# A layer step on one Trainium2 core: where the per-layer embedding products are done, and how the routing plan is computed

## What was changed

The Ple products of tiles 0 to 3 are done in the routing plan: two tiles ahead of the count product and two between the rank product and the token product. Their input and weights are loaded and split in the last round of the mixer loop, ScalarE takes the squares and copies the products out, and the multiplication by the norm's row is done tile by tile at the end. Tiles 4 to 8 stay behind the experts, and all of them precede the first transposes; the tiles are finished in another order. Residual rows are loaded to a region that is free when the last expert product is done. The plan's constants are made earlier by GpSimd, the plan's casts come after the one-hot matrices, the block number of a slot is found by rounding, and the token of a slot is used without a copy for the first block. The halves of the transposed rows are handed on separately. The last expert's place for weight splits takes the first half of the gate weights, then the Ple weights, then the rest.

```diff
+        NW = 4
+        LATE = list(range(NW, TILES))
+        LATE_BANKS = [2, 4, 0, 6, 4]
+        assert len(LATE) == len(LATE_BANKS)
+        G_ORDER = [NW, NW + 1, NW + 2, NT] + list(range(NW + 3, NT)) + list(range(NW))
+        RE_ORDER = LATE + list(range(NW))
...
+            def window_ple(t):
+
+                if t == 0:
+                    pe.wait_ge(s("p_split"), 3)
+                    pe.wait_ge(s("h_ready"), 2 * TILES)
+                elif t >= 2:
+                    pe.wait_ge(s("en_ready"), 2 * t - 2)
+                for half in range(2):
+                    last = product3(bank[(6, 3)[t % 2] + half][:, :], lambda k: pw_hi[:, k * TW + t * P:k * TW + (t + 1) * P],
+                                    lambda k: pw_lo[:, k * TW + t * P:k * TW + (t + 1) * P],
+                                    lambda k: wple_w_hi[:, k, half * BANK:(half + 1) * BANK],
+                                    lambda k: wple_w_lo[:, k, half * BANK:(half + 1) * BANK], range(PC))
+                last.then_inc(s("ple_done"), 1)
+
+            window_ple(0)
+            window_ple(1)
...
+            window_ple(2)
+            window_ple(3)
...
             total1 = pe.snap(blocks_in_all(pe) + 1)
-            pe.wait_ge(s("xT_ready"), total1)
-            for t in range(TILES):
-                if t == TILES - 3:
-                    h_transposes(0)
-                ple(t)
+            pe.wait_ge(s("xT_ready"), pe.snap(2 * total1 + 1))
+            for m in range(len(LATE)):
+                ple(m)
+            h_transposes(0)
...
+                if n == TILES:
+                    dve.wait_ge(s("p_high"), 1)
+                    lo(pw_lo, pw_in, pw_hi).then_inc(s("p_split"), 1)
+                    dve.wait_ge(s("p_high"), 2)
+                    lo(wple_w_lo[:, 0, :], wple_w[:, 0, :], wple_w_hi[:, 0, :]).then_inc(s("p_split"), 1)
...
-            dve.wait_ge(s("iota_ready"), 1)
-            step(V.tensor_scalar(R["order"], R["iota"][:, 0:NG], -1.0, float(NG), ALU.mult, ALU.add))
...
-            bigt = R["big"][:, 0:C * (BLOCKS - 1)].rearrange("p (c b) -> p c b", c=C)
-            step(V.tensor_tensor(bigt, bc(R["pos"], P, C, BLOCKS - 1), R["first"][:, 1:BLOCKS].unsqueeze(1).to_broadcast([P, C, BLOCKS - 1]), ALU.is_ge))
-            step(V.tensor_reduce(R["blk"], bigt, AX.X, ALU.add))
+            step(V.tensor_scalar(R["blk"], R["pos"], 1.0 / P, (1.0 - P) / (2 * P), ALU.mult, ALU.add))
+            step(V.tensor_scalar(R["blk"], R["blk"], ROUND, -ROUND, ALU.add, ALU.add))
...
-            for q in range(2):
-                V.tensor_tensor(hs[:, q * TILES:(q + 1) * TILES], bc(R["mod"][:, q * TILES:(q + 1) * TILES], P, TILES, P),
-                                R["iota"].unsqueeze(1).to_broadcast([P, TILES, P]), ALU.is_equal).then_inc(s("hot_ready"), 1)
+            for at, end in HOT:
+                V.tensor_tensor(hs[:, at:end], bc(R["mod"][:, at:end], P, end - at, P),
+                                R["iota"].unsqueeze(1).to_broadcast([P, end - at, P]), ALU.is_equal).then_inc(s("hot_ready"), 1)
+            own.did(V.tensor_scalar(plan_u[:, 2 * NE:], R["end"][:, NE - 1:NE], -1.0, float(BLOCKS), ALU.mult, ALU.add))
+            own.did(V.tensor_copy(plan_u[:, 0:NE], R["first_b"]))
+            own.did(V.tensor_copy(slots_u.rearrange("p q t -> p (q t)"), R["pos"]))
+            own.wait()
+            V.tensor_copy(plan_u[:, NE:2 * NE], R["cnt"]).then_inc(s("plan_ready"), 1)
...
+            def final_first(k):
+
+                q = k + (PC if k >= KC // 2 else 0)
+                dve.wait_ge(s("w_high"), STEPS * NE + q + 1)
+                V.scalar_tensor_tensor(out=gu_lo[:, k, :, 0:HE], in0=raw_gu[0][:, k, :, :], scalar=gain(NE, k),
+                                       in1=gu_hi[:, k, :, 0:HE].bitcast(F32), op0=ALU.mult, op1=ALU.subtract).then_inc(s("w_split"), 1)
...
-                dve.wait_ge(s("xh_ready"), n)
-                own.did(lo(xl[:, 0:4].rearrange("p k t -> p (k t)"), bank[0][:, :], xh[:, 0:4].rearrange("p k t -> p (k t)")))
+                dve.wait_ge(s("xh_ready"), dve.snap(2 * n - 1) if not isinstance(n, int) else 2 * n - 1)
+                lo(xl[:, 0:4].rearrange("p k t -> p (k t)"), bank[0][:, :], xh[:, 0:4].rearrange("p k t -> p (k t)")).then_inc(s("xT_ready"), 1)
+                dve.wait_ge(s("xh_ready"), dve.snap(2 * n) if not isinstance(n, int) else 2 * n)
                 lo(xl[:, 4:8].rearrange("p k t -> p (k t)"), bank[1][:, :], xh[:, 4:8].rearrange("p k t -> p (k t)")).then_inc(s("xT_ready"), 1)
...
+            dve.wait_ge(s("ple_done"), NW)
...
+                if t < NW:
+                    own.did(V.tensor_tensor(en[t], en[t], ple_row, ALU.mult))
...
+            def window_en(t):
+
+                act.wait_ge(s("ple_done"), t + 1)
+                if t == 0:
+                    act.wait_ge(s("finalp_done"), 1)
+                    act.wait_ge(s("out_stored"), 32)
+                    act.wait_ge(s("h_ready"), 2 * TILES)
+                for half in range(2):
+                    cs = slice(half * BANK, (half + 1) * BANK)
+                    if t + half > 0:
+                        act.wait_ge(s("sse_ready"), 2 * t + half)
+                    A.activation(junk_e[:, cs], bank[(6, 3)[t % 2] + half][:, :], ACT.Square, accum_out=sse[:, half, t:t + 1]).then_inc(s("sse_ready"), 1)
+                    A.activation(en[t][:, cs], bank[(6, 3)[t % 2] + half][:, :], ACT.Copy).then_inc(s("en_ready"), 1)
...
+            window_en(0)
...
-            for part in SPLITS:
+            for part in ("A0", "A1"):
+                split(0, part)
+            window_en(2)
+            window_en(3)
+            act.wait_ge(s("sse_ready"), 2 * NW)
+            for part in ("B", "D0", "D1"):
                 split(0, part)
             b_xT(1)
...
             dve.wait_ge(s("lg_ready"), TILES)
-            dve.wait_ge(s("out_done"), 2 * TILES)
+            dve.wait_ge(s("iota_ready"), 1)
...
+            def plan_consts():
+
+                pool.wait_ge(s("yoff_done"), SN)
+                own.did(G.iota(R["iota"], [[1, P]], base=0, channel_multiplier=0, allow_small_or_imprecise_dtypes=True))
+                own.did(G.iota(R["order"], [[-1, NG]], base=NG, channel_multiplier=0, allow_small_or_imprecise_dtypes=True))
...
+                if n == SN + 2:
+                    plan_consts()
...
+            sp.wait_ge(s("down_done"), total)
+            for t in range(3):
+                h_load(t)
             sp.wait_ge(s("y_stored"), sp.snap(16 * total + 16))
             sp.sem_inc(s("blocks_over"), 1)
             sp.wait_ge(s("w_split"), STEPS * NE + 2 * KC + PC)
-            for t in range(3):
-                h_load(t)
+            sp.dma_start(fin_row, i["norm_final"].partition_broadcast(P)).then_inc(s("fin_loaded"), 16)
...
-        hx = [rows_at(f"hx{n}", H2 + 4 * D * n) for n in range(3)]
+        hx = [rows_at(f"hx{n}", DH + 4 * D * n) for n in range(3)]
```

More of the change, by code:

```diff
@@ L29 @@
 EPS = 1e-6
+ROUND = 1.5 * 2.0 ** 23
 class Own:
@@ L265, in build @@
+        wple_w_hi, wple_w_lo = (v(placed(f"wple_w_{q}", R0 + 4 * GU + n * 4 * PC * D, PC * D, F32R), "p (k n) -> p k n", k=PC)
+                                for n, q in enumerate(("hi", "lo")))
+        assert RF <= GU // 2 and W1 + 4 * PC * D + 8 * PC * TW <= R0 + 4 * GU
+        DH = SLOT[0] + 4 * GU
+        a_hi, a_lo = ([v(placed(f"a_{q}{n}", at + 4 * D * j, D, F32R), "p (k t) -> p k t", k=KC) for n, at in enumerate((B1, H2))]
                       for j, q in enumerate(("hi", "lo")))
@@ L272, in build @@
         yout = [rows_at(f"yout{n}", H1 + 4 * D * n) for n in range(2)]
-        en = [rows_at(f"en{t}", SLOT[0] + 4 * GU + 4 * D * t if t < DC else R0 + 4 * GU + 4 * D * (t - DC) if t < 2 * DC else H1 + 8 * D)
-              for t in range(TILES)]
-        assert TILES == 2 * DC + 1
+        en = [rows_at(f"en{t}", 4 * D * t if t < NW else R0 + 4 * GU + 4 * D * (t - NW) if t < NT else H1 + 8 * D) for t in range(TILES)]
+        assert NT - NW <= DC
         gu_hi, gu_lo = (w[:, 0:GU].rearrange("p (k w n) -> p k w n", k=KC, w=2) for w in (w_hi, w_lo))
@@ L320, in build @@
                         ("hot", 2 * TILES * NE), ("tmp", 2 * TILES * NE), ("rank", TILES * NE), ("vec", 6 * TILES),
-                        ("cnt", NE), ("base", NE), ("end", NE), ("big", max(NE * MAXB, 2 * TILES * (BLOCKS - 1))), ("upto", NE * NE),
-                        ("iota", P), ("first", BLOCKS), ("order", NG), ("tok", TILES), ("blk", 2 * TILES), ("mod", 2 * TILES),
-                        ("pos", 2 * TILES), ("valid", TILES)):
+                        ("cnt", NE), ("first_b", NE), ("base", NE), ("end", NE), ("blk", 2 * TILES), ("mod", 2 * TILES), ("pos", 2 * TILES)):
+            R[name] = carve(w)
+        R["big"] = R["tmp"][:, 0:NE * MAXB]
+        carve = carver(work_c, WC)
+        for name, w in (("upto", NE * NE), ("iota", P), ("first", BLOCKS), ("order", NG), ("tok", TILES), ("valid", TILES)):
             R[name] = carve(w)
@@ L507, in _ @@
```

(154 more changed lines are left out.)

92 lines of the change are left out of this document (40 added, 52 removed).

## The computation

```python
def decoder_layer(h, p_i, ...):
    ...
    h = h + jnp.concatenate([y_ssd, y_gm], axis=-1) @ w_out
    h = h + hierarchical_moe(rms_norm(h, norm_ffn), w_router_group, b_router_group,
                             w_router_expert, b_router_expert, w_gate, w_up, w_down)
    e = rms_norm(p_i.astype(h.dtype) @ w_ple, norm_ple)          # 256 -> 1024
    gate = jax.nn.sigmoid(rms_norm(h, norm_pg) @ w_pg)           # 1024 -> 1024
    h = h + gate * e
    return h, new_conv, new_ssm.astype(ssm_state.dtype), v

def trunk(...):
    ...
    y = rms_norm(h, norm_final)

def hierarchical_moe(m, ...):
    ...
    _, g_sel = lax.top_k(lg, TOP_K_GROUP)            # 1 group of 4
    top_v, top_i = lax.top_k(le_g, TOP_K_EXPERT)     # 2 experts of its 4
    ...
    for e in range(N_EXPERTS):
        hid = jax.nn.silu(t @ w_gate[e]) * (t @ w_up[e])
        y = y + comb[:, e:e + 1] * (hid @ w_down[e])
```

## Baseline

| | |
|---|---|
| median of 3 runs | 1115.55 us (1115.17 to 1120.45) |
| span of the profiled execution (no separate time of it is given) | 1113.1 us |
| TensorE busy | 1045.5 us (94%) |
| VectorE busy | 693.7 us (62%) |
| ScalarE busy | 504.7 us (45%) |
| GpSimd busy | 188.5 us (17%) |
| mean granted TensorE clock | 0.980 |
| routing plan: from the last logits to the first expert product | 473.6 to 507.1 us |

### Profiler output for the unedited kernel

The page is one execution under the profiler, slowest core; times in us unless marked ns, Lnnn a source line. Parts: engine busy times, 40 slices in busy tenths (PEclk is TensorE's granted clock), DMA queues, the critical chain, the costliest instruction groups (busy, mean ns, idle before and its releaser), DMA issues.

```text
span 1113.1 us, 17532 instructions
## 1 busy us (share of the span) xinstructions
PE 1045.5 (94%) x6217; PEld 901.5 (81%) x6218; DVE 693.7 (62%) x1123; ACT 504.7 (45%) x873; POOL 188.5 (17%) x336
## 2 busy tenths in 40 slices
PE   7999999999899999838999999999999999999896
PEld 5877799986676788727988998898899999878685
DVE  4432575822867666175689468999945753676664
ACT  6733222033111121252678357887835662554332
POOL 2611000100111222210010000001000000065541
PEclk9999999999999999958999999999999999999999
DMA  8993400222412452247599566999956744142431
GB/s 331 278 275 74 158 16 1 77 80 99 140 68 80 168 201 76 102 143 276 190 383 363 215 262 252 359 364 387 359 212 254 266 172 160 44 170 91 163 144 57
DMA packets 71704, 209.02 MB, mean 188 GB/s; under 512 B 10863, under 2 KB 36079, under 8 KB 58730
## 3 DMA queue, kind: packets, MB, share of 16 engines
q1 hardware_dynamic: 61546, 174.02, 44.0%
q0 software_dynamic: 6512, 21.77, 5.5%
q10 hardware_dynamic: 3600, 12.62, 2.8%
HBM read 169.74 MB, written 38.65 MB: 187 GB/s over the span
## 4 chain that ended last, share of the span: by engine, by line
PE 80%; DVE 10%; issue 4%; ACT 3%; DMA 1%; DVEq 1%; POOL 1%; ACTq 0%; POOLq 0%; another core or an unknown queue 0%
PE bank L605 14%; PE bank L607 13%; PE bank L606 13%; PE bank L599 4%; PE bank L630 4%; PE bank L632 4%; PE bank L631 4%; PE bank L701 3%; PE bank L702 3%; PE bank L703 3%; PE bank L852 2%; PE bank L854 2%; PE bank L853 2%; DVE w_lo L1545 2%; PE bank L593 2%
## 5 line engine op out<-in xcount | busy, mean ns | idle before, releaser
L605 PE MATMUL bank<-w_hi,xh 128*128 128x256 f32 x768 | 220.4, 287 | 2.7 <-DVE xl L1054 2.7
L606 PE MATMUL bank<-w_lo,xh 128*128 128x256 f32 x768 | 218.1, 284 | 0.0
L607 PE MATMUL bank<-w_hi,xl 128*128 128x256 f32 x768 | 218.0, 284 | 0.0
L1545 DVE SCALAR_TENSOR_TENSOR w_lo<-raw_gu,cols,w_hi 128x512 fp32r<-128x512 f32 x264 | 177.9, 746 | 7.8 <-ACT w_hi L1941 6.2
L1941 ACT ACTIVATE w_hi<-raw_gu,cols 128x512 fp32r<-128x512 f32 x264 | 165.4, 711 | 21.6 <-PE bank L607 16.4
L605 PEld LDWEIGHTS bank<-w_hi,xh 128*128 128x128 f32 x768 | 148.0, 193 | 5.4 <-issue 3.1
L606 PEld LDWEIGHTS bank<-w_lo,xh 128*128 128x128 f32 x768 | 148.2, 193 | 0.5
L607 PEld LDWEIGHTS bank<-w_hi,xl 128*128 128x128 f32 x768 | 148.1, 193 | 0.0
L605 PE MATMUL bank<-w_hi,hid_hi 128*128 128x512 f32 x192 | 80.6, 420 | 12.0 <-DVE hid_lo L1054 11.9
L2238 POOL COPY index_u<-token_u 128x1 uint32 (+1 forms) x25 | 8.1, 326 | 426.3 <-PE bank L599 404.5
L607 PE MATMUL bank<-w_hi,hid_lo 128*128 128x512 f32 x192 | 75.3, 392 | 0.0
(11 more groups left out here) (373 smaller groups left out, 2161.0 us busy)
## 6 DMA issues: line engine op xcount, KB each, us to landing
raw_gu<-in_w_gate_up SPq DMA_DIRECT2D x64, 1024.0 KB, 4.9
raw_d<-in_w_down_rows SPq DMA_DIRECT2D x32, 1024.0 KB, 6.7
y_rows<-yb ACTq DMA_DIRECT2D x24, 512.0 KB, 6.4
raw_w<-in_w_in_blocks SPq DMA_DIRECT2D x20, 512.0 KB, 6.5
y_rows<-ones SPq DMA_DIRECT2D x16, 512.0 KB, 6.7
xr<-in_x_prompt_t SPq DMA_DIRECT2D x8, 512.0 KB, 9.2
xst<-in_x_prompt SPq DMA_DIRECT2D x8, 512.0 KB, 10.0
raw_o<-in_w_out SPq DMA_DIRECT2D x8, 512.0 KB, 3.5
```

Of the source, the lines that this page charges most:

```text
L605: nc.tensor.matmul(out, lh(k), rh(k), start=(k == 0), stop=False)
L606: nc.tensor.matmul(out, lh(k), rl(k), start=False, stop=False)
L607: last = nc.tensor.matmul(out, ll(k), rh(k), start=False, stop=(k == (K or len(ks)) - 1))
L1545: ins = V.scalar_tensor_tensor(out=gu_lo[:, k, :, cols_], in0=raw_gu[q // KC][:, k, :, :], scalar=gain(e, k), in1=gu_hi[:, k, :, cols_].bi ...
```

## On the chip

Run time went down by 0.63%.

The changed kernel takes 1109.72 us (median of 9 runs, 1105.30 to 1111.89), the kernel before beside it 1115.17 us (9 runs, 1113.53 to 1120.76). The ratio is 0.9937, with a 95% interval of 0.9920 to 0.9953: 0.63% faster, 7.0 us by the ratio. The forecast was 1106.5 us in a range of 1100 to 1113.

A forecast was written before the change was run, and what follows sets the result against it. The prediction took two stretches where TensorE waits, in the routing plan and behind the experts, as what the change shortens: -4.3 - 6 + 1.3 = -9 us, giving 1106.5 us, range 1100 to 1113.

The forecast's parts named there:

- The plan: Routing plan, where TensorE idles 7.96 us before the count products: earlier, shorter VectorE chain and earlier first-block rows save 4.3 us.
- extra work (8.8 us): ScalarE in the routing plan: an estimated 10 us more from the Ple tiles put there, of which nothing was counted.
- The expert loop: Loop over expert blocks: no term in the sum; passing half the transposed rows on sooner was counted for the first block.
- the dropped casts: Routing plan: dropping casts and passing half of the first block's transposed rows on sooner save an estimated 1.5 us together.
- The end: Behind the experts: five Ple tiles end before the residual sum (about 986); gate product at about 990.5, 6 us earlier.
- VectorE's multiplications: End of the kernel: four multiplications of 128x1024, 1.3 us each; three hide behind products, one in the sample tile costs 1.3 us.

## Looking back

### Why the prediction was right, and which of its terms were not

The kernel became 0.63% faster (ratio 0.9937, interval 0.9920 to 0.9953) because three stretches on the path to the end became shorter, by 11.0 us together, against 2.0 us of new waits: the routing plan by 3.8 us, the expert loop by 3.4 us and the way from the residual sum (expert rows added to the residual rows) to the second tile's transposes by 3.8 us. That is 9.05 us behind the router's last logits, by two profiles cut at the same events; two more profiles of the kernel before lie within 0.4 us of the first in this sum. The forecast was a sum of -9 us and 1106.5 us; the direction was right, and the time, 1109.72 us, lay in the range. That the sum fits to 0.1 us is luck, as the terms show.

- **The plan, forecast at -4.3 us, measured at -3.8.** VectorE's chain begins 0.04 us behind the last logits instead of 1.55, and the block numbers come by two steps of 0.17 us where a comparison of 0.73 and a reduction like it stood. With the Ple products (those of the per-layer embedding, from a given input) taken out of the plan again, its length was 29.42 us against 33.48 before: the shorter chain is the cause. With the products in it the plan took 28.4 to 29.7 us in four profiles, so the 48 matmuls went in at no cost that this scatter shows. They did not go in unseen, as was assumed. The two tiles ahead hold the count products back by 2.1 us, and ScalarE, whose extra work (8.8 us) was counted as nothing, now ends the stretch: it takes the first block's rows 1.3 us late. TensorE makes up for it: without the inserted products the 9 count products took 2.09 us and the 18 token products 4.32, at a granted clock of 0.50; with them 1.06 and 2.45, at 1.00, the upper of its two levels, since TensorE had been busy just before.
- **The expert loop, forecast at nothing, measured at -3.4 us.** Rows are split into a high and a low part for the products. The prediction saw that half of a block's rows is handed on sooner, and counted it for the first block alone, in 1.5 us together with the dropped casts. It acts in the blocks that do not wait for weights, 15 of 24: all but the first of them take 18.33 us instead of 18.59. VectorE writes the low parts of the rows and then that of the hidden half for which TensorE waits; in the block at 867 us the first part starts 0.6 us sooner against the transposes, and the last 0.45. The wait on it added up to 5.8 us before and is gone after. With VectorE made to wait for both halves again it was 4.1 us, such a block took 18.46 us, and the loop got 2.7 us longer, of which about 1 us lies in the blocks that wait for weights, the scatter of these between profiles. The other half of a block's gain fits ScalarE's two halves following each other without a wait, which was not tried alone.
- **The end, forecast at -6 us, measured at -3.0** (+0.8 up to the residual sum, -3.8 behind it). The forecast left the end of the sum where it was (about 986 us; 986.1 before) and let the gate product start 6 us sooner, since no Ple tile stands between the transposes and it. That mechanism was right: the gate product starts 7.3 us behind the start of the sum instead of 12.8, and with four tiles' products put back behind the experts, the way from the residual sum to the second tile's transposes was 17.4 us instead of 14.7. Two things were left out of the size. First, with nothing to do for 4.2 us ahead of the transposes TensorE fell to half clock (granted 0.50 from 986 to 992 us): the first gate products took 0.43 us each instead of 0.23, and the first half of the gate product 7.3 us instead of 5.6. Second, the residual sum came 0.8 us later against the loop, though the store of the last expert rows was issued 2.2 us earlier against the last block's transposes: three residual loads, 1.5 MB, now go out 1 us ahead of that store, which lands 7.5 us after its issue instead of 2.9, and the gathers wait for it. With the loads issued behind the store, it landed after 2.6 us and the sum came 3.2 us sooner. The Trainium skill, in "DMA: Bandwidth & Descriptors", section "Issuing engines are not separate DMA queues", says that transfers started by different engines run on the same 16 DMA engines and interleave; the trace agrees, with 7.5 us to the landing beside the loads and 2.6 without them.
- **VectorE's multiplications, forecast at +1.3 us, measured at +1.2**: one of the four, 1.14 us, stands on the chain in the sample tile.

So two errors in the middle, -3.4 that was not seen and 3.0 too much at the end, cancelled. The measured gain is smaller than 9 us because of the stretch ahead of the plan, in which both kernels now and then run partly at half clock: the last logits came between 473.0 and 479.8 us in eight profiles, three of them of the kernel before (473.6 to 476.6). At the same granted clock in that stretch the two kernels reach them within 0.7 us of each other. The Trainium skill, in "TensorE: Matmul & The Clock Gate", section "Part 1: The HAM clock gate", says that the monitor behind the clock runs on without regard to where a kernel starts, so that one kernel differs from run to run; the trace agrees that runs differ, with a granted clock of 1.00 and 0.96 in this stretch of the kernel before and 1.00, 0.96 and 0.92 with the change, and no run here shows why. The mean of the profiles at hand is 477.0 us with the change and 474.6 without. This would turn -9.05 into -6.7, near the -7.0 of the ratio, but with five and three profiles it stays open whether the change makes the lower clock more frequent.

### What to carry to other kernels

Work moved into another engine's wait is not free by its length alone: look at what it holds back, and at the clock level at which it leaves TensorE, in both places; here the two nearly cancelled in the plan (29.4 us without the work, 28.4 to 29.7 with it), and half clock took 1.7 us of the 6 hoped for at the end. An order of writes inside a loop body counts once for each turn that waits for nothing longer, some 15 times in 24 here. A load that is issued early, on a transfer path that a needed store shares, can cost what it was meant to save.

### What the runs showed of the hardware

Half clock in part of one stretch (granted clock 0.92 or 0.96 instead of 1.00 over 88 us) goes with up to 6.8 us of difference between executions on one core: the stretch of the same matmuls ahead of the plan ended between 473.0 and 479.8 us. Small products ran at a granted clock of 1.00 behind inserted work and at 0.50 without it: 9 of them took 1.06 and 2.09 us. Three loads of 512 KB, issued 1 us ahead of a store of 512 KB, moved the store's landing by 4.9 us (7.5 us after its issue instead of 2.6).
